# A hybrid retention and window-attention layer: the 64-row products of a tile put side by side on TensorE

**Profiler page.** How to read it: one execution, slowest core, us unless ns; L and a number is a source line. 1 busy time by engine, 2 the same in 40 slices (tenths; PEclk the granted TensorE clock), 3 DMA queues, 4 the chain that set the end, 5 groups by cost and what they waited for, 6 DMA issues and landing times.

```text
span 305.2 us, 7052 instructions; the slowest of 8 cores (298.4 to 305.2 us)
## 1 busy us (share of the span) xinstructions
PE 270.8 (89%) x1734; PEld 132.2 (43%) x1734; DVE 188.9 (62%) x573; ACT 186.3 (61%) x355; POOL 174.4 (57%) x194
## 2 busy tenths in 40 slices
PE   1676989788897999999999999999999997999975
PEld 1523445334353545454545454444535353344431
DVE  1525445426697585858585859494949496567661
ACT  3835347985837666575758485757655569377630
POOL 2126754514983939393847474747474748566930
PEclk9995798999999999999999999999999999799997
DMA  6999999979988886989897958695755545244521
GB/s 178 279 333 311 289 317 325 222 134 294 290 173 216 206 131 204 140 183 168 145 192 158 191 133 215 110 205 135 174 98 128 93 121 100 79 124 138 148 96 69
DMA packets 62983, 55.30 MB, mean 181 GB/s; under 512 B 44288, under 2 KB 46432, under 8 KB 62944
## 3 DMA queue, kind: packets, MB, share of 16 engines
q1 hardware_dynamic: 61888, 53.80, 72.9%
q0 software_dynamic: 1056, 1.05, 2.4%
HBM read 37.14 MB, written 8.39 MB: 149 GB/s over the span
## 4 chain that ended last, share of the span: by engine, by line
PE 46%; DVE 19%; issue 12%; ACT 8%; SPq 5%; DMA 4%; POOL 4%; DVEq 1%; POOLq 0%; ACTq 0%
PE p_b L471 28%; PE p_b L683 7%; DMA s_rt<-rope 4%; DVE s_ys L1061 4%; PE p_b L483 4%; POOL s_Pbf L1245 3%; SPq L360 3%; PE p_b L551 3%; DVE s_bst L1050 3%; DVE s_par L1032 2%; DVE s_ssq L993 2%; DVE s_qkn L1003 2%; DVE s_xr L1091 2%; ACT s_w_in_bf L767 1%; DVE s_w_out_bf L966 1%
## 5 line engine op out<-in xcount | busy, mean ns | idle before, releaser
L471 PE MATMUL p_b<-s_w_in_bf,s_xT 128*128 128x512 bf16 (+1 forms) x688 | 152.2, 369 | 8.8 <-DVE s_qkn L1003 4.2
L471 PEld LDWEIGHTS p_b<-s_w_in_bf,s_xT 128*128 128x128 bf16 x688 | 63.8, 100 | 72.7 <-issue 20.5
L683 PE MATMUL p_b<-s_w_out_bf,s_mT 128*128 128x512 bf16 x256 | 61.5, 394 | 0.1
L1245 POOL TENSOR_TENSOR s_Pbf<-s_Pff,s_EBc 128x512 bf16<-128x512 f32 x32 | 39.9, 1268 | 26.2 <-ACT s_Pff L866 26.2
L1254 POOL TENSOR_TENSOR s_mixed<-s_ys,s_gates 128x512 bf16<-128x512 f32 x16 | 20.3, 1267 | 49.3 <-ACT s_gates L846 44.6
L866 ACT ACTIVATE s_Pff<-p_b,s_mtmp 128x512 f32<-128x512 f32 x54 | 35.3, 684 | 11.6 <-POOL s_Pbf L1245 11.1
L683 PEld LDWEIGHTS p_b<-s_w_out_bf,s_mT 128*128 128x128 bf16 x256 | 25.3, 101 | 32.9 <-issue 6.4
L1018 DVE TENSOR_TENSOR s_sT<-p_b,s_par 128x256 bf16<-128x256 f32 x32 | 12.1, 420 | 31.4 <-PE p_b L588 31.4
L1091 DVE TENSOR_TENSOR s_xr<-p_b,s_xr 128x512 f32<-128x512 f32 x32 | 22.0, 687 | 10.7 <-PE p_b L683 10.7
L1245 POOL TENSOR_TENSOR s_Pbf<-s_Pff,s_EBp 128x512 bf16<-128x512 f32 x22 | 27.8, 1284 | 0.0
L866 ACT ACT_TABLE_LOAD x11 | 14.1, 1283 | 19.5 <-PE p_b L551 19.5
(11 more groups left out here) (107 smaller groups left out, 380.8 us busy)
## 6 DMA issues: line engine op xcount, KB each, us to landing
s_xs<-x SPq DMA_DIRECT2D x16, 512.0 KB, 5.6
s_xr<-x SPq DMA_DIRECT2D x16, 512.0 KB, 6.5
out<-s_xr SPq DMA_DIRECT2D x32, 256.0 KB, 2.7
s_st<-w_in SPq DMA_DIRECT2D x9, 512.0 KB, 12.8
s_rt<-rope SPq DMA_DIRECT2D x16, 256.0 KB, 7.1
s_xr<-w_in SPq DMA_DIRECT2D x6, 512.0 KB, 14.8
s_w_out_bf<-w_in SPq DMA_DIRECT2D x4, 512.0 KB, 11.9
s_st<-w_out SPq DMA_DIRECT2D x4, 512.0 KB, 9.0
```

Source lines behind the costliest of these rows:

```text
L471: ins = pe.matmul(out[:, 0:n], xT[t % NXT][:, c, :], w_in_bf[:, c, c0:c0 + n], start=c == 0, stop=c == 7)
L683: ins = pe.matmul(b_out(t)[hf][:, :], mT[t % 2][:, c, :], w_out_bf[:, c, hf * 512:(hf + 1) * 512], start=first and c == chunks[0], stop=la ...
L1245: pool.tensor_tensor(Pbf[2 * g + which][:, :], p_buffer(t, which, g), EB[:, g * 4:(g + 1) * 4, :].rearrange("p h i -> p (h i)"), ALU.mult) ...
```

**Starting point.**

- time, median of 3 runs: 305.41 us (304.2 to 305.72)
- the profiled execution: 306.78 us; span of its slowest core (core 4) 305.2 us
- busy in the span: TensorE 270.8 us (89%), VectorE 188.9, ScalarE 186.3, GpSimd 174.4
- one tile of the loop, q/k projection to q/k projection: 141.62 to 157.40 us
- in that tile: copy of v on ScalarE (L800): starts 146.41, 0.60 us
- the first two exponentials (L866): start 145.26, 1.26 us together
- GpSimd's first two multiplies (L1245): start 146.09, 2.50 us together
- VectorE's mask of the retention scores (L1018): starts 148.22; its last product's slot on TensorE ended at 147.97
- VectorE's state update (L1032), behind the state product: starts 150.26, 0.87 us; no gap on VectorE from here to the scaling of q and k, which ends at 157.5

**Computes.**

```python
h = rms_norm(x, norm_w)                                   # x: (8, 2048, 1024)
rq, rk, rv, rg, sq, sk, sv, sg = split(h @ w_in)          # 256 256 512 512 512 128 128 512
# A) retention, 4 heads, dk 64, dv 128, chunks of 128
rq, rk = rotary(rq), rotary(rk)
intra = (rq @ rk.T * decay) @ rv;  cross = (rq * xi) @ state;  state = g*state + (rk*zeta).T @ rv
ro = group_norm(intra + cross) * ret_norm_w * silu(rg)
# B) window attention, 8 query heads, 2 kv heads of 64, window 128: a block of 128
#    queries sees its own block of keys ("cur") and the one before ("prev")
sq, sk = rms_norm(sq), rms_norm(sk)
p = softmax([sq @ sk_band.T / 8 + bias(dist), sink])
so = (p[..., :-1] @ sv_band) * silu(sg)
out = x + concat(ro, so) @ w_out
```

**Modification.** On TensorE the order of tiles 0 to 11 becomes: q/k projection, v projection, current scores, previous scores, retention scores, local q projection, retention gate projection, state, retention output, and on as before. The retention scores go to the banks of the two gates (2 and 3) instead of 6 and 4, so they wait for the gates of the tile before, and the gates' projections wait for the mask of the retention scores. The retention output, whose bank holds the second current score, takes over the wait for the current exponentials. The state product keeps its bank (5, that of the first previous score) and its wait. On ScalarE the copy of v stands ahead of the current exponentials.

```diff
--- before.py
+++ after.py
@@ -198,7 +198,7 @@
 
 
         B_QK, B_V, B_SQ, B_SKV, B_RG, B_SG = bank[0], bank[1], bank[0], bank[1], bank[2], bank[3]
-        B_SC, B_SP, B_PS = [bank[6], bank[4]], [bank[5], bank[7]], [bank[6], bank[4]]
+        B_SC, B_SP, B_PS = [bank[6], bank[4]], [bank[5], bank[7]], [bank[2], bank[3]]
         B_KV, B_PR, B_O, B_PV = bank[5], bank[4], [bank[7], bank[6]], [bank[5], bank[7]]
 
         L_SC, L_PS, L_SP, L_PR = [bank[0], bank[1]], [bank[0], bank[1]], [bank[6], bank[4]], bank[7]
@@ -512,18 +512,18 @@
                 project(f, b_skv(f), C_SKV, 256, p_skv)
 
             def proj_rg(t):
-                if t == 0:
-                    pe.wait_ge(v_xT, 2 * LEAD + 2)
-                if 0 < t <= TAIL:
+                if t < TAIL:
+                    pe.wait_ge(v_sT, 2 * t + 1)
+                if t == TAIL:
                     pe.wait_ge(a_gr, t)
                 if t > TAIL:
                     pe.wait_ge(v_ot, 2 * t - 3)
                 project(t, B_RG, C_RG, 512, p_rg)
 
             def proj_sg(t):
-                if t == 0:
-                    pe.wait_ge(a_vb, 3)
-                if 0 < t <= TAIL:
+                if t < TAIL:
+                    pe.wait_ge(v_sT, 2 * t + 2)
+                if t == TAIL:
                     pe.wait_ge(a_gs, t)
                 if t > TAIL:
                     pe.wait_ge(v_ot, 2 * t - 2)
@@ -582,7 +582,14 @@
 
             def ret_scores(t):
                 wait_qkT(pe, t)
-                pe.wait_ge(a_p, n_scores(t) + 2)
+                if t == 0:
+                    pe.wait_ge(v_xT, 2 * LEAD + 2)
+                    pe.wait_ge(a_vb, 3)
+                if 0 < t < TAIL:
+                    pe.wait_ge(a_gr, t)
+                    pe.wait_ge(a_gs, t)
+                if t >= TAIL:
+                    pe.wait_ge(a_p, n_scores(t) + 2)
                 for h in range(4):
                     lo = (h % 2) * 64
                     ins = pe.matmul(b_ps(t)[h % 2][:, (h // 2) * 128:(h // 2 + 1) * 128],
@@ -656,10 +665,8 @@
             def out_part(t, hf, chunks):
 
                 first, last_one = chunks in (ALL, UPPER), chunks in (ALL, LOWER)
-                if first and hf == 0 and t + 1 < TAIL:
+                if first and t + 1 < TAIL:
                     pe.wait_ge(a_p, n_scores(t + 2))
-                if first and hf == 1 and t + 1 < TAIL:
-                    pe.wait_ge(v_sT, 2 * t + 4)
                 if first and hf == 0 and TAIL <= t + 1 < NT:
                     pe.wait_ge(a_gr, t + 2)
                 if first and hf == 1 and TAIL <= t + 1 < NT:
@@ -722,13 +729,13 @@
             for t in range(TAIL):
                 f = t + LEAD
                 proj_qk(f)
+                proj_v(f)
                 scores_cur(t)
-                proj_v(f)
                 if t > 0:
                     scores_prev(t)
-                proj_rg(t)
                 ret_scores(t)
                 proj_sq(f)
+                proj_rg(t)
                 ret_state(t)
                 ret_out(t)
                 proj_skv(f)
@@ -924,9 +931,9 @@
                 cast(n)
             for t in range(NT):
                 f = t + LEAD
-                exps(t, 0)
                 if f < NT:
                     copy_v(f)
+                exps(t, 0)
                 if t > 0:
                     exps(t, 1)
                 if t > 0 and f + 2 < NT:
```

**Outcome.** The kernel now needs 2.9% more time.

The changed kernel took 314.99 us (median), the kernel before 305.42 us beside it. The ratio is 1.0294, with a 95% interval of 1.0256 to 1.0332: slower by 2.9%. Some executions ran slower, at a granted clock of 0.81 to 0.84 on four cores (here one of 335.09 us); the medians hold them and the ratios do not, so a ratio is not always the quotient of two medians. The profiled execution took 315.33 us, its slowest core (core 4 again) 313.8 us; the mean granted clock of that core is 0.971 against 0.964 before.

What follows compares the result with a forecast made beforehand. The chain from the state product through VectorE to the next q/k projection was taken to close each tile; a 0.65 us later start over ten tiles gives 6.5 us, tiles 0 and 1 about +0.5: 312 us, range 307.5 to 316.

Steps and rivals of the forecast that it cites:

- the exponentials would be late: On ScalarE, current scores behind v's projection and the copy of v first: the table load starts 2.06 us later.
- The switches between 64-row products and the rest: On TensorE, one group of 64-row products instead of three saves 2 x 0.21 = 0.42 us a tile.
- the state product would wait for the exponential in the bank that it overwrites: On TensorE, the state product waits for the previous block's first exponential and starts 0.65 us later than before.
- the 1.05 us of waiting forecast: On TensorE, the state product's wait of about 1.05 us for the previous block's first exponential.
- VectorE's chain behind the state product: From the state product's start to the next q/k projection, 7.70 us before; claimed to stay as long as it was.
- the 0.65 us a tile that were forecast: The state product's later start lengthens the tile from 15.78 to 16.4 us; ten tiles give 6.5 us.
- +0.5 us was forecast for tiles 0 and 1: Tiles 0 and 1: one exponential wait goes away, attention waits for GpSimd; net about +0.5 us.
- The strongest way to the other side: Exponential in time for the state product, chain 0.42 us shorter in eleven tiles, about 301 us; chance of faster 0.10.

**Why the prediction was right on the time, and wrong on the path.**

The main cause: the change puts the current block's scores behind v's projection, and ScalarE's copy of v ahead of their exponentials, so these start 2.04 us later in every steady tile. GpSimd's multiplies of the previous block then end 12.88 us into the tile instead of 10.78. VectorE's cast of the state to bf16, which in these traces does not finish until they have, ends 13.03 us into the tile instead of 12.15. That is 0.88 us, and the tile grew by 0.88 us, from 15.78 to 16.66. With the current scores put back ahead of v's projection, and their exponentials ahead of the copy of v, the kernel took 303.93 us (0.9976 of the kernel before). With nothing undone, and only the cast moved to where GpSimd is idle, it took 308.21 us (1.011), and the tile 16.02 us: that takes back 0.64 of the 0.88 us. The remaining 0.24 us is left to the late exponentials on two other ways, a product of TensorE and squares of ScalarE that come behind them.

- That the exponentials would be late, and by how much, was right: 2.06 us were forecast, the table load came 2.04 us later. It is the root: when the copy of v was put back behind the first two exponentials, they came 0.32 us earlier, the tile shrank by 0.32 us, and the kernel took 310.72 us (1.0203).
- The switches between 64-row products and the rest, of which 0.42 us a tile were to be saved, were right too: two projections and the whole group take 4.21 us (3.55, 0.44, and 0.22 taken from before the change), where the same parts took 4.62 (1.82, 0.32, 1.83, 0.33, 0.10 and 0.22). But the place they were saved in was not what set the tile.
- That the state product would wait for the exponential in the bank that it overwrites, and start 0.65 us later, was right as an event: it started 8.70 us into the tile instead of 8.08. Of the 1.05 us of waiting forecast, a part was a wait that the forecast did not have: the local q projection, now closer behind q/k, waits 0.25 to 0.34 us for the rotation that reads its bank. It was covered by the longer wait behind it.
- The step that failed is the next one: VectorE's chain behind the state product was taken to be "as long as it was", so that the state product's start sets the tile. With the state product in a bank that it need not wait for, it started 0.65 us earlier than in the changed kernel, and the tile stayed 16.66 us (313.55 us, 1.0322 of the kernel before). The chain behind it was never of fixed length. It holds the pair of casts, and that took 0.58 us with GpSimd's work behind the exponentials cut to 64 columns, 1.39 before the change, 1.65 after it, and 2.29 when it started earlier beside the same multiplies.
- So the 0.65 us a tile that were forecast came out as 0.88, and 312 us as 314.99, inside the range of 307.5 to 316. Both paths start at the same late exponentials, which gives the direction; that the sizes are near is luck, as the one hangs on a bank and the other on when GpSimd is done. The forecast read the absence of gaps on VectorE as work; a part of it was waiting inside an instruction.
- The rest of the sum was off as well, and cancels in part. On core 4 the nine steps from tile 2 to tile 11 grew by 9.36 us. The step behind them grew from 10.37 to 11.44 us: with no x left to scale, its casts took 0.57 us before, and 1.65 us beside the late multiplies. Ahead of them, where +0.5 us was forecast for tiles 0 and 1, the state product of tile 2 came 1.94 us earlier (100.39 instead of 102.33); no run was made on why.
- The 0.42 us of switches never reached the time. With the state product in the bank that it need not wait for, it started 8.05 us into the tile, only 0.03 earlier than before the change, as the wait for the rotation had taken the rest. And with GpSimd's previous-block multiplies and scaling of x cut to 64 columns as well, which leaves the casts at 0.67 us, the tile was 15.90 us (303.97 us for the kernel, 0.9984), because ScalarE's squares of q stand behind its exponentials and VectorE's sum waited 0.81 us for them.
- The strongest way to the other side, 301 us, needed the exponentials in time for the state product. Taking that wait alone away left 313.55 us, and with the exponentials as early as before the change, where one of the two groups of switches is still saved, the kernel took 303.93 us, the same as before within the interval (0.9939 to 1.0012).

**What to carry to other kernels.**

Before work is gathered to save switches on the engine that is busiest, look for what each product releases: here the new order saved TensorE about 0.42 us a tile, and delayed by 2.04 us the exponentials that GpSimd, VectorE and TensorE itself then wait for. An engine without gaps need not be working: compare the duration of an instruction with the shortest of its kind in the same trace, and where it is several times that, look at what GpSimd did at that moment. The wait inside the cast had no semaphore, and the chain of waits went past it.

**What the runs showed of the hardware.**

VectorE's cast of 64x256 fp32 elements in SBUF to bf16 took 0.25 us at its shortest and, in the changed kernel, up to 1.29 us when GpSimd was at an elementwise instruction over SBUF; it then ended about 0.15 us after GpSimd's. In the changed kernel's tile 3 both casts were caught, the first behind a multiply and the second behind the scaling of x (VectorE, then GpSimd):

```profile
120.03 2.43 DVE L1049 CAST s_Tb<-s_par 64x256 bf16<-64x256 f32 x2
```

```profile
118.67 2.50 POOL L1252 TENSOR_TENSOR s_Pbf<-s_Pff,s_EBp 128x512 bf16<-128x512 f32 x2
121.15 1.16 POOL L1230 TENSOR_SCALAR s_xn<-s_xs,s_ss 128x1024 bf16<-128x1024 f32 x1
```

The pair took 2.43 us there, and the step of the state product around it 17.43 us instead of 16.66. The reverse is seen before the change: in the step of 15.29 us between tiles 10 and 11 there is no x left to scale, the pair took 0.57 us, and the tile is 0.49 us shorter than the usual 15.78. The Trainium skill, page "SBUF — State Buffer", section "Who interferes with whom", says that VectorE and GpSimd share a pair of SBUF ports, that casts are among the instructions that can take it, and that whichever comes second is blocked for the whole instruction of the first. The traces agree: 0.60 us for two casts with GpSimd idle, 2.29 us beside its multiplies.

Entering and leaving 64-row products cost TensorE about 0.10 and 0.11 us: a projection ahead of such a group takes 1.83 us instead of 1.73, a pair of 512-column scores 0.32 or 0.33 us alone and 0.44 us for two pairs together with more 64-row products behind them. The Trainium skill, page "TensorEngine Tiling (Array Packing)", section "Key Properties", says that a change of the tiling mode drains TensorE. The traces agree that each change costs time, 0.10 and 0.11 us here; that the drain is what takes it, no run shows.
